# Squared-ReLU feed-forwards by seven products: another order on three engines, and the token scale in twelve columns

**Profiler page.** One profiled execution on the slowest core, in us unless ns is written; L12 is line 12 of the kernel. 1 busy time (PEld: TensorE's weight loads), 2 busy tenths in 40 slices (PEclk: granted clock), 3 DMA queues, 4 the chain that ended last, 5 costly groups with the idle time before them and its releaser, 6 DMA issues. The chain is left out here.

```text
span 2782.7 us, 44112 instructions
## 1 busy us (share of the span) xinstructions
PE 2624.5 (94%) x17357; PEld 2533.1 (91%) x17357; DVE 1727.5 (62%) x2295; ACT 953.3 (34%) x1824; POOL 1492.9 (54%) x1527
## 2 busy tenths in 40 slices
PE   7999998999997999999999999989889999799998
PEld 7997698899997999999999898979889999699997
DVE  5217946666666777778646464654756666677776
ACT  3113734333333444442413223232433333344444
POOL 6543423566665878773222222252366665588783
PEclk9999989999999999999999999999999999899999
DMA  6321031333335444432232242433133334544432
GB/s 194 71 54 33 4 116 55 113 131 128 133 129 199 147 139 140 140 122 81 43 107 32 93 58 73 82 116 116 57 141 131 130 130 156 185 140 148 140 131 92
DMA packets 161789, 308.21 MB, mean 111 GB/s; under 512 B 61628, under 2 KB 76988, under 8 KB 160816
## 3 DMA queue, kind: packets, MB, share of 16 engines
q1 hardware_dynamic: 86656, 243.19, 25.9%
q10 hardware_dynamic: 74656, 61.22, 7.5%
q0 software_dynamic: 272, 0.98, 0.1%
HBM read 204.18 MB, written 95.85 MB: 108 GB/s over the span
## 5 line engine op out<-in xcount | busy, mean ns | idle before, releaser
L727 POOL TENSOR_TENSOR w_lo<-w_raw,w_hi 128x256 fp32r<-128x256 f32 (+1 forms) x478 | 433.9, 920 | 280.9 <-ACT w_hi L2260 280.7
L987 PE MATMUL psum<-a_hi,w_hi 128*128 128x288 f32 x2032 | 438.5, 298 | 13.2 <-DVE low L1703 10.8
L987 PE MATMUL psum<-op_h,w_hi 128*128 128x288 f32 x2040 | 369.8, 305 | 79.1 <-ACT low L2332 38.1
L1703 DVE TENSOR_TENSOR low<-low,psum 128x576 f32<-128x576 f32 x441 | 330.4, 750 | 172.3 <-PE psum L987 170.0
L987 PE MATMUL psum<-a_lo,w_hi 128*128 128x288 f32 x2032 | 437.2, 297 | 0.0
L987 PE MATMUL psum<-a_hi,w_lo 128*128 128x288 f32 x2032 | 437.0, 297 | 0.0
L2260 ACT ACTIVATE w_hi<-w_raw 128x256 fp32r<-128x256 f32 (+1 forms) x478 | 209.8, 456 | 565.7 <-POOL w_raw L741 366.6
L987 PEld LDWEIGHTS psum<-op_h,w_hi 128*128 128x128 f32 x2040 | 310.4, 195 | 88.4 <-issue 64.6
L987 PEld LDWEIGHTS psum<-a_hi,w_hi 128*128 128x128 f32 x2032 | 330.3, 190 | 14.7 <-DVE low L1703 11.7
L987 PEld LDWEIGHTS psum<-a_lo,w_hi 128*128 128x128 f32 x2032 | 329.8, 190 | 0.0
L987 PEld LDWEIGHTS psum<-a_hi,w_lo 128*128 128x128 f32 x2032 | 329.6, 190 | 0.0
(11 more groups left out here) (313 smaller groups left out, 4617.0 us busy)
## 6 DMA issues: line engine op xcount, KB each, us to landing
w_raw<-in_wall SPq DMA_DIRECT2D x159, 512.0 KB, 4.5
ffn_rows<-low SPq DMA_DIRECT2D x224, 288.0 KB, 2.1
mid<-ffn_rows SPq DMA_DIRECT2D x52, 576.0 KB, 3.7
rbc<-ffn_rows SPq DMA_DIRECT2D x50, 576.0 KB, 3.7
mid<-in_wall SPq DMA_DIRECT2D x32, 512.0 KB, 4.4
low<-in_x ACTq DMA_DIRECT2D x16, 576.0 KB, 8.8
high<-in_mem_in ACTq DMA_DIRECT2D x32, 257.0 KB, 4.2
out_mem_s<-high ACTq DMA_DIRECT2D x32, 257.0 KB, 3.2
```

What stands on the lines that cost most here:

```text
L727: nc.gpsimd.tensor_tensor(w_lo_flat[:, at], src, w_hi_flat[:, at].bitcast(F32), ALU.subtract)\
L987: r = mm(psum[:, bank + i, 0:QT], v[:, at.start + P * k:at.start + P * (k + 1)], rows(part, k)[:, qtok(i)], start=start and k == 0 and n == 0,
L1703: V.tensor_tensor(dst, dst, two(bank), ALU.add).then_inc(dn_read, 1)
```

**Starting point.**

| what | value |
|---|---|
| time, median of 3 runs (lowest, highest) | 2778.97 us (2775.98, 2780.82) |
| the profiled execution: its time, its span | 2784.48 us, 2782.7 us |
| granted TensorE clock, mean | 0.978 |
| busy share of TensorE, VectorE, ScalarE, GpSimd | 94%, 62%, 34%, 54% |
| matmuls of the seven-product feed-forwards | line 987 |

**Task.**

```python
def rmsnorm(x, g):
    xf = x.astype(jnp.float32)
    y = xf * lax.rsqrt(jnp.mean(xf * xf, axis=-1, keepdims=True) + EPS)
    return (y * g.astype(jnp.float32)).astype(x.dtype)
...
def sq_relu_ffn(x, g, w1, w2):          # w1: (1024, 4096), w2: (4096, 1024)
    h = jax.nn.relu(rmsnorm(x, g) @ w1)
    return (h * h) @ w2
...
        xp = xp + sq_relu_ffn(xp, norm_ffn_g[l], w_ff1[l], w_ff2[l])
        xs = xs + sq_relu_ffn(xs, norm_ffn_g[l], w_ff1[l], w_ff2[l])
```

**Patch.**

- At the beginning the low parts of B22 are made later (behind the low parts of T1, T2 and T3), the high parts of T3 and T4 behind the first product's copy. GpSimd does its first two weight sums ahead of its first low part.
- The token scale was three broadcast sums (128x384 each) with three reciprocals and a root of 128x1152. Now twelve one-column matmuls put the sums into 96x12; mean, root and reciprocal work on that; VectorE spreads it over diagonals (96x576, twice), and TensorE broadcasts these with ones (four matmuls, copied out by ScalarE). TensorE's order: sums behind product 3, broadcasts behind products 4 and 5.
- In each pair VectorE does relu(c21) ahead of two T sums, and ScalarE's last square of a pair moves behind the first copy of the next pair.
- At the turn the load of the third down weights, the rows for chunk 1 and the store of B21 are issued earlier on SyncE; three rows of x return together and the fourth later; VectorE and ScalarE take the rows of chunk 0 in another order.

```diff
-LAST = [("T1", 3), ("T2", 3), ("B21", 3), ("B22", 3)] + [("T3", k) for k in range(4)] + [("T4", 3)]
-LOW_AT = {x: n + 1 for n, x in enumerate(FIRST + LATER + LAST)}
+EARLY_LOW = [("B11", k) for k in range(4)] + [("B21", k) for k in range(3)]
+LATE_LOW = [("T1", 3), ("T2", 3), ("B21", 3)] + [("T3", k) for k in range(4)] + [("B22", k) for k in range(4)] + [("T4", 3)]
+LOW_AT = {x: n + 1 for n, x in enumerate(FIRST + EARLY_LOW + LATE_LOW)}
...
-CHUNK0_AT = ("A", "A", "mid", "H0", "H1", "A", "mid")
+CHUNK0_AT = ("A", "A", "H0", "H1", "mid", "A", "mid")
...
                         sp.wait_ge(d_lo, 14 * FC * f + 2)
                         rows_in(0, 1)
+                        sp.wait_ge(f_done, n0 + NPU - 7 + 3)
+                        rows_in(0, 2)
+                        rows_in(0, 3)
                         sp.wait_ge(f_split, n0 + NPU)
-                        rows_in(0, 2)
-                        sp.wait_ge(f_done, n0 + NPU - 7 + 3)
-                        rows_in(0, 3)
                         rows_in(0, 4)
...
                     keep(p, "B22")
-                    if p == PAIRS - 1:
-                        sp.wait_ge(d_lo, 14 * FC * f + 6)
-                        rows_in(0, 6)
                     if f == 1 and p >= PAIRS - 2:
                         sp.wait_ge(h_sq, 4 * n + 3)
                         sp.dma_start(ffn_b12[:, p % 2, :], c12).then_inc(b12_out, 16)
                     sp.wait_ge(t_out, 4 * n + 1)
                     keep(p, "T1")
+                    if p == PAIRS - 1:
+                        sp.wait_ge(d_lo, 14 * FC * f + 10)
+                        rows_in(0, 6)
+                        next_rows(1, 0)
+                        sp.wait_ge(f_split, n0 + NPU + 7)
+                        down_load(2)
+                        sp.wait_ge(h_sq, 4 * n + 4)
+                        keep(p, "B21")
                     sp.wait_ge(t_out, 4 * n + 2)
                     keep(p, "T3")
                     sp.wait_ge(t_out, 4 * n + 3)
                     keep(p, "T2")
-                    sp.wait_ge(h_sq, 4 * n + 4)
-                    keep(p, "B21")
+                    if p < PAIRS - 1:
+                        sp.wait_ge(h_sq, 4 * n + 4)
+                        keep(p, "B21")
                     sp.wait_ge(t_out, 4 * n + 4)
                     keep(p, "T4")
-                next_rows(1, 0)
                 sp.wait_ge(c_out, 32 * PAIRS * (f + 1))
                 sp.wait_ge(up_out, 64 * PAIRS * (f + 1))
                 sp.wait_ge(t4_out, 16 * PAIRS * (f + 1))
-                for k in range(4):
-                    if k == 1 and f == 1:
-                        sp.wait_ge(b12_out, 32)
-                    if k == 3:
-                        sp.wait_ge(d_lo, 14 * FC * f + 12)
+
+                def x_return(k):
                     sp.dma_start(x[:, 4 + k, :], x_hold[k]).then_inc(x_in[4 + k], 16)
+
+                if f == 1:
+                    sp.wait_ge(b12_out, 32)
+                for k in range(3):
+                    x_return(k)
                 for d in range(DUNITS):
                     c, j = divmod(d, 4)
+                    if d == 1:
+                        sp.wait_ge(d_lo, 14 * FC * f + 12)
+                        x_return(3)
                     if c + 1 < FC:
                         for i in range(max(2 * j, d == 0), min(2 * j + 2, 7)):
                             next_rows(c + 1, i)
@@ -661,7 +675,7 @@
                         sp.wait_ge(d_lo, 14 * FC * (f + 1))
                         sp.wait_ge(b12_out, 32)
                         sp.dma_start(stage_at["rbc"], ffn_b12).then_inc(staged["rbc"], 16)
-                    if d + 2 < DUNITS:
+                    if 0 < d < DUNITS - 2:
                         sp.wait_ge(f_split, n0 + NPU + 7 * (d + 1))
                         down_load(d + 2)
 
...
+                def column_sums(bank):
+
+                    pe.wait_ge(ssq_done, KT * (2 * f + 2))
+                    for n in range(NC):
+                        r = mm(psum[0:COLT, bank, QT + n:QT + n + 1], squares_at(2 * f + 1)[0][:, COLT * n:COLT * (n + 1)],
+                               ones[:, 0:1], start=True, stop=True)
+                    r.then_inc(aux_done, 1)
+
+                def spread_scale(h, bank):
+
+                    pe.wait_ge(diagonal, 2 * f + h + 1)
+                    if h:
+                        pe.wait_ge(rstd_copied, 2 * f + 1)
+                    for i in range(2):
+                        r = mm(psum[:, bank + i, 0:QT], ones[0:COLT, :], c21[0:COLT, qtok(i)], start=True, stop=True)
+                    r.then_inc(rstd_done, 1)
...
                     elif p == 1:
-                        pe.wait_ge(aux_read, sums + NT)
+                        pe.wait_ge(rstd_copied, 2 * f + 2)
                     else:
                         pe.wait_ge(c_relu, 4 * (PAIRS * f + p - 1))
                     product(X, at, kt, rows, True, False, ready)
@@ -1021,16 +1057,20 @@
                     else:
                         pe.wait_ge(up_read, r0 + 4 * p)
                     product(V, at, kt, rows, True, True, ready)
-                    if first:
-                        token_sums(sums, 2 * f + 1, W)
                     at, kt, rows, ready = begin(2)
                     pe.wait_ge(copied, 2 * (PAIRS * f + p) + 1)
                     product(X, at, kt, rows, False, False, ready)
+                    if first:
+                        column_sums(W)
                     at, kt, rows, ready = begin(3)
                     product(Z, at, kt, rows, True, True, ready)
+                    if first:
+                        spread_scale(0, W)
                     at, kt, rows, ready = begin(4)
                     pe.wait_ge(up_read, r0 + 4 * p + 1)
                     product(X, at, kt, rows, False, False, ready)
+                    if first:
+                        spread_scale(1, W)
                     at, kt, rows, ready = begin(5)
                     product(V, at, kt, rows, True, True, ready)
                     at, kt, rows, ready = begin(6)
...
                         if k == 3:
-                            for b, kb in LATER:
+                            for b, kb in EARLY_LOW:
                                 lowered(b, kb)
...
                 def up(p):
                     X, Z, V_, W = up_banks(f, p)
                     done, at, sq = n0 + 7 * p, 4 * (p0 + p), 4 * (p0 + p)
@@ -1634,26 +1682,38 @@
                         for k in range(4):
                             dve.wait_ge(o_scaled, 8 * f + 4 + k + 1)
                             difference(operand_raw("T3", k), 4 + k, 1, operand_raw("T3", k))
-                        for o, k in LAST[3:6]:
-                            lowered(o, k)
-                        sums_read(sums, W)
-                        for o, k in LAST[6:]:
-                            lowered(o, k)
-                        dve.wait_ge(held, 64 * (f + 1))
+                        lowered("T3", 0)
                     else:
                         late_sums(p - 1, 2)
+                    if final:
+                        rows_low(0, 0)
                     if p0 + p:
                         dve.wait_ge(up_out, 64 * (p0 + p))
                     dve.wait_ge(copied, 2 * (p0 + p) + 2)
                     dve.wait_ge(f_done, done + 3)
                     joined(c12, c22, two(X))
-                    if final:
-                        rows_low(0, 0)
+                    if first:
+                        lowered("T3", 1)
+                        dve.wait_ge(aux_done, sums + 1)
+                        V.tensor_scalar(mean12[0:COLT, :], psum[0:COLT, W, QT:QT + NC], 1.0 / D, EPS, ALU.mult, ALU.add)\
+                            .then_inc(aux_read, 1)
+                        lowered("T3", 2)
+                        dve.wait_ge(ff_root, f + 1)
+                        V.reciprocal(rstd12[0:COLT, :], root12[0:COLT, :]).then_inc(ff_sum, 1)
+                        dve.wait_ge(held, 64 * (f + 1))
+                        dve.wait_ge(ff_sum, f + 1)
+                        scale_diagonal(0)
+                        lowered("T3", 3)
+                        lowered("B22", 0)
+                        lowered("B22", 1)
                     dve.wait_ge(f_done, done + 4)
                     joined(c11, c11, two(Z))
                     if first:
-                        dve.wait_ge(aux_read, sums + NT)
-                        V.reciprocal(rbc[:, tok(0)], rbc[:, tok(0)]).then_inc(ff_sum, 1)
+                        dve.wait_ge(rstd_done, 2 * f + 1)
+                        scale_diagonal(1)
+                        lowered("B22", 2)
+                        lowered("B22", 3)
+                        lowered("T4", 3)
                     else:
                         dve.wait_ge(up_read, at + 2)
                         relu(c11, 0)
@@ -1662,30 +1722,27 @@
                     dve.wait_ge(f_done, done + 5)
                     joined(c22, c22, two(X))
                     if first:
```

(116 more changed lines are left out.)

**Predicted.** The prediction took TensorE as the bound, with wins only where it stops. Terms of 13.5, 12 and 12 us gave 37.5 us per feed-forward, 75 for both; with 4 us for the clock, it forecast 2700 us, range 2682 to 2724.

**Effect.** The edit saved 2.8% of the run time.

The changed kernel takes 2700.11 us (median of 4 runs, 2697.45 to 2703.87) against 2779.89 us before (4 runs, 2775.98 to 2781.32): a ratio of 0.9716, with a 95% interval of 0.9699 to 0.9733. That is 79.8 us less. The profiled execution has a span of 2698.6 us instead of 2782.7 us, and TensorE is busy for 97% of it instead of 94%.

What follows compares the result with a forecast made beforehand.

Steps and rivals of the forecast that it cites:

- the pairs: In each pair, TensorE's third product waits for ScalarE's copy; moving relu and square wins 13.5 us per feed-forward.
- the read at the beginning: TensorE stands 7.5 us until VectorE reads the last projection's bank; moving three low parts away wins about 3.5 us.
- the token sums: At the beginning of each feed-forward, TensorE's 3.6 us of waiting at the broadcast sums go.
- the second pair's wait: The second pair waits 5.2 us for the scale's reciprocals and root; this goes in each feed-forward.
- the turns: At the turn of each feed-forward, the early load and the first down bank read together win 12 us, perhaps more.
- the clock: TensorE's lower granted clock after long stops returns a few more us, put at 4; new small waits may take them.
- the late load: At the turn, third down weights issue behind x while TensorE stands 10.11 us; issuing them ahead removes about all.
- the first read of a down bank: At the turn, of 4.47 us before this read, only 2 us were expected back.

**Why the prediction was right in its sum and wrong in some of its terms.**

The forecast was 2700 us with a range of 2682 to 2724 us; 2700.11 us were measured. That the sum came out to the microsecond is luck, as its terms missed both ways. For both feed-forwards, forecast against what the intervals between equal events in the two traces give: the pairs 27 and 33.2 us, the read at the beginning and the token sums 14 and 26.8 us, the second pair's wait 10.4 and 0.8 us, the turns 24 and 17.9 us, the clock 4 us and no term of its own.

- **The pairs: the mechanism was right, the size too small.** The forecast was that TensorE's third product waits for a ScalarE copy behind a square and a late relu, and that 27 us for both feed-forwards go with the reordering. This is the main cause of the measured outcome, 33.2 of the 78.7 us that the intervals add up to: with both moves put back the kernel took 2732.95 us instead of 2700.11 us, and the 14 waits in a feed-forward and the period of 23.45 us from pair to pair (22.40 us changed) came back. The term was taken from the idle time in front of one matmul, 0.84 us in most pairs; the period shrank by 1.05 us, and the 28 intervals between pairs by 33.2 us together, as six of them had taken 23.9 to 24.1 us. The forecast also read as if both moves were needed. With the square alone or the relu alone put back the kernel took 2700.2 us.
- **The read of the last projection's bank: over half of it was missed.** TensorE's second product waits until VectorE has read that bank. I gave this 3.5 us a feed-forward, for three low parts that move away from a run of "nine" ahead of the read, 10.71 us long. TensorE's wait of 7.5 us fell to 0.66 us, and counted from the first matmul the read ended 8.9 us earlier. The view had been cut at 462 us. The run is ten low parts and 11.92 us long, and in front of it VectorE stood 5.19 us for the high parts of B11. ScalarE made those only behind a weight's high part, for which it waited 4.15 us, until GpSimd had made its second weight sum. The changed kernel makes B11's high parts first and lets GpSimd sum early. With that order alone put back the read ended 3.7 us later and the kernel took 2710.80 us; the other 5.2 us fit the three low parts, by the traces. The order on ScalarE and GpSimd was part of the change, and the forecast gave it nothing.
- **The token scale: its waits went, and others came.** The forecast took 3.6 us (at the broadcast sums) and 5.2 us (the second pair's copy, behind reciprocals and root) off each feed-forward. Both waits are gone. VectorE's three reciprocals of 128x384, 2.54 to 2.56 us each, have become one of 96x12 in 0.21 us. But from VectorE's add behind the third product of the first pair to the same add of the second pair it was 30.3 us before and is 29.4 us now, and 30.3 and 30.4 us in the second feed-forward. TensorE now stops 3.4 us for the first diagonal, which VectorE makes between low parts of T3, and the granted clock is 0.66 of full speed on average from 475 to 485 us, which holds most of this stop and the first broadcast (0.50, the level of 1.2 GHz, from 477 to 482 us). The step that failed is that these 5.2 us would go: counted over the stretch, 0.8 us of 10.4 us for both feed-forwards came back. The twelve columns were not run alone, so this rests on the two traces.
- **The turn: the late load was a cause, not the whole one.** TensorE stood 10.11 us ahead of the third down unit. The forecast put all of it down to the late load of the third down weights, and took VectorE, the named releaser, for a mere follower. With the load early 7.10 and 4.28 us stay at the two turns (10.1 and 11.3 us before); with the load put back alone the waits were 11.50 and 11.74 us and the kernel took 2714.43 us. What stays is an in-order chain that the named releaser did point at: the rows of chunk 1 are asked for behind x, ScalarE and VectorE take them ahead of the next down adds, and TensorE waits for those adds. With one of these transfers asked for ahead of x, the wait fell to 1.2 us at both turns, another of 1.43 and 2.74 us came up at the next rows, and the kernel took 2695.84 us. Of the 4.47 us before the first read of a down bank I expected 2 us back; it is 4.88 us. By the trace VectorE still makes two low parts (2.10 us) right ahead of that read; no run moves them. I expected 24 us of the turns. Counting the last pair's adds too, they gave 17.9 us.
- **The clock.** I had put 4 us on TensorE's clock and on new waits together. No run isolates it. The mean granted clock rose from 0.978 to 0.988, and what that gave lies inside the intervals above.

For the order in the pairs and the load at the turn there are runs that undo them. The shares of the beginning come from one run and from the traces, and those of the token scale from the traces alone.

This is the stretch of the scale in the changed kernel, by windows of 10 us (busy time of TensorE, its weight loads, VectorE, ScalarE, GpSimd, then the granted clock, DMA share and GB/s):

```profile
475.00:485.00 10.00, 7.54 (x30) 6.88 (x31) 9.89 (x10) 1.46 (x4) 6.95 (x5) 0.66 0.00 1
485.00:495.00 10.00, 10.00 (x75) 9.86 (x74) 9.21 (x11) 4.25 (x7) 6.98 (x5) 1.00 0.40 111
```

VectorE is full in the first window while TensorE runs 30 matmuls; the windows of 10 us from 495 us on, at a granted clock of 1.00, hold 77 each. And this is what ScalarE and VectorE wait for at the third down unit of the changed kernel, with the issue of that transfer on SyncE:

```profile
862.32 1.16 ACT L2379 ACTIVATE a_hi<-mid 128x1152 fp32r<-128x1152 f32 x1 [5.79 <-DMA mid<-ffn_rows]
```

```profile
863.51 0.76 DVE L1649 TENSOR_TENSOR a_lo<-mid,a_hi 128x576 fp32r<-128x576 f32 x1 [8.46 <-ACT a_hi L2379]
864.19 0.75 DVE L1760 TENSOR_TENSOR low<-low,psum 128x576 f32<-128x576 f32 x1
```

```profile
854.42 0.35 SPq L592 DMA_DIRECT2D mid<-ffn_rows  x1
```

The transfer issued at 854.42 us lets ScalarE go at 862.32 us, 7.9 us later; VectorE's add (L1760), for which TensorE stands, is behind both. Issued ahead of x, in the kernel that took 2695.84 us, this transfer took 3.6 us at the first turn and 4.0 us at the second. The Trainium skill, in "DMA: Bandwidth & Descriptors", under queues, rings and completion order, says that each DMA engine consumes the descriptors of a ring in ring order. The times agree with it: 7.9 us behind three rows of x on the same queue, 3.6 us ahead of them.

**What to carry to other kernels.**

Where engines work in order, look for a short operation that TensorE needs and that stands behind one which waits for a third engine: moving it past that one cost nothing here and paid in every repetition, and one such move in the chain was enough. Size it by the period between equal events, not by the idle time in front of one instruction. Follow a wait back past the window's edge and past the first engine, and when a load is moved forward, ask which transfer behind the same queue is awaited next.

**What the hardware showed that I had not expected.**

Up to the last projection ahead of the first feed-forward all kernels run the same code, but it did not take the same time. In the profile of the kernel before and in that with the start order back the first product started at 463 us, in the other six profiles between 457.6 and 458.9 us. The three windows of 10 us from 340 to 370 us show the granted clock at 0.79, 0.50 and 0.69 in the kernel before, and at 1.00, 0.69 and 0.96 in the changed one. Looked at more finely, it is 0.50 (the lower level, 1.2 GHz) from 346 to 366 us before and from 354 to 360 us in the changed one. TensorE had been busy for 19.90 us of the 20 us ahead of 340 us in both. An instruction of VectorE ahead of this stretch starts at 340.66 us before and 341.02 us in the changed kernel, one behind it at 382.05 and 377.25 us. So 4.8 us of the 84.1 us between the two profiled spans are not the change's, and the intervals counted from the first matmul (78.7 us) leave them out. Why the clock falls earlier in two of the eight profiles stays open. The Trainium skill, in "TensorE: Matmul & The Clock Gate", in the part on the clock gate ("What's actually happening"), says that the number of matmuls at the lower clock at a kernel's start varies from run to run of one kernel. These profiles show such a variation 340 us into the kernel, in code that is the same.
